# Weight slabs cast from DRAM to DRAM ahead of use, in an eight-core encoder trunk

## The diff under test

GpSimd still loads the first six mixer slabs straight into SBUF, and SyncE writes them back. Every other slab is cast by GpSimd from DRAM to DRAM, in the order of first use, into `f_keep` or `m_keep`. Four casts are issued behind the first two slabs, two behind each of the next four, and the rest follow with four in flight. SyncE loads all feed-forward slabs, and all mixer slabs past the sixth, from the copies; a load waits for the cast of its slab. The write-backs of feed-forward slabs are gone.

```diff
--- before.py
+++ after.py
@@ -13,6 +13,8 @@
 
 FRING = 3
 MRING = 2
+DIRECT = 6
+CASTS = 4
 RMS_EPS = 1e-6
 LN_EPS = 1e-5
 MASK = -1e30
@@ -348,7 +350,7 @@
         return w2d.rearrange("(j p) n -> p j n", p=128)[:, 8 * s:8 * s + 8, half * 512:(half + 1) * 512]
 
 
-    fplan, mplan = [], []
+    fplan, mplan, first_use = [], [], []
     mlps, mixers, norms = [], [], []
     for step in steps():
         name = step[0]
@@ -357,6 +359,7 @@
             mlps.append((g, l))
             fplan += [("up", l, s) for s in range(8)]
             fplan += [("down", l, half, s) for half in range(2) for s in range(4)]
+            first_use += fplan[-16:]
         if name == "mgain":
             g, l = step[1:]
             mixers.append((g, l))
@@ -364,8 +367,10 @@
                 mplan += [("in", l, s) for s in (2, 3, 0, 1)] + [("out", l, s) for s in range(2)]
             else:
                 mplan += [("q", l, s) for s in range(2)] + [("o", l, s) for s in range(2)]
+            first_use += mplan[-6 if l < 2 else -4:]
         if name == "k" and step[2] == 0:
             mplan += [("k", None, s) for s in range(2)] + [("v", None, s) for s in range(2)]
+            first_use += mplan[-4:]
         if name == "pchain" and step[2] == 0:
             norms.append(step[1])
     def weights(kind, l, *s):
@@ -377,11 +382,15 @@
         return panel(w2d, *s)
 
 
-    f_first = [key not in fplan[:i] for i, key in enumerate(fplan)]
-    m_first = [key not in mplan[:i] for i, key in enumerate(mplan)]
+
     f_kept, m_kept = list(dict.fromkeys(fplan)), list(dict.fromkeys(mplan))
     f_keep = nc.dram_tensor("f_keep", [len(f_kept), 128, 4096], BF16, kind="Internal").ap()
     m_keep = nc.dram_tensor("m_keep", [len(m_kept), 128, 4096], BF16, kind="Internal").ap()
+    casts = [key for key in dict.fromkeys(first_use) if key not in mplan[:DIRECT]]
+
+    def kept(key):
+
+        return f_keep[f_kept.index(key)] if key in f_kept else m_keep[m_kept.index(key)]
 
     norm_before = dict(zip(norms[1:], norms))
     mlp_before = dict(zip(mlps[1:], mlps))
@@ -399,9 +408,8 @@
 
         m_f = [sem(f"fslot_in{i}") for i in range(FRING)]
         m_m = [sem(f"mslot_in{i}") for i in range(MRING)]
-        m_fh = [sem(f"fslot_back{i}") for i in range(FRING)]
+        m_cast = [sem(f"cast{i}") for i in range(CASTS)]
         m_mh = [sem(f"mslot_back{i}") for i in range(MRING)]
-        m_fk = [sem(f"fslot_kept{i}") for i in range(FRING)]
         m_mk = [sem(f"mslot_kept{i}") for i in range(MRING)]
         m_x = [[sem(f"x_in{i}{t}") for t in range(4)] for i in range(2)]
         m_out = [[sem(f"out{i}{t}") for t in range(4)] for i in range(2)]
@@ -430,14 +438,14 @@
         d_sb, d_PT, d_on = mark("dve_sb"), mark("dve_PT"), mark("dve_on")
         block = es.enter_context(nc.Block())
 
-        def f_in(n):
-
-            turns = f_first[n % FRING:n + 1:FRING]
-            return (m_f[n % FRING], 16 * sum(turns)) if f_first[n] else (m_fh[n % FRING], 16 * (len(turns) - sum(turns)))
-
         def m_in(n):
-            turns = m_first[n % MRING:n + 1:MRING]
-            return (m_m[n % MRING], 16 * sum(turns)) if m_first[n] else (m_mh[n % MRING], 16 * (len(turns) - sum(turns)))
+
+            i, n0 = n % MRING, DIRECT // MRING
+            return (m_m[i], 16 * (n // MRING + 1)) if n < DIRECT else (m_mh[i], 16 * (n // MRING + 1 - n0))
+
+        def cast_done(key):
+            n = casts.index(key)
+            return m_cast[n % CASTS], 16 * (n // CASTS + 1)
 
         @block.sync
         def _(sp):
@@ -446,44 +454,37 @@
                 sp.dma_start(out=vF[:, l, :], in_=wsT_d[l]).then_inc(m_ws[l], 16)
             sp.dma_start(out=vF[:, 2, 0:128], in_=id_d[:, :]).then_inc(m_id, 16)
             sp.dma_start(out=vF[0:1, 3, 0:512], in_=hm_d[:, :]).then_inc(m_hm, 16)
-            f = m = 0
-
-            def keep_f():
-                nonlocal f
-                if f_first[f]:
-                    sp.wait_ge(*f_in(f))
-                    sp.dma_start(out=f_keep[f_kept.index(fplan[f])], in_=fslots[f % FRING][:, :, :].rearrange("p a b -> p (a b)")).then_inc(m_fk[f % FRING], 16)
-                f += 1
+            m = fl = 0
+            ml = DIRECT
 
             def keep_m():
                 nonlocal m
-                if m_first[m]:
+                if m < DIRECT:
                     sp.wait_ge(*m_in(m))
-                    sp.dma_start(out=m_keep[m_kept.index(mplan[m])], in_=mslots[m % MRING][:, :, :].rearrange("p a b -> p (a b)")).then_inc(m_mk[m % MRING], 16)
+                    sp.dma_start(out=kept(mplan[m]), in_=mslots[m % MRING][:, :, :].rearrange("p a b -> p (a b)")).then_inc(m_mk[m % MRING], 16)
                 m += 1
 
-            fl, ml = 0, 0
-
             def load_f(*last):
 
                 nonlocal fl
-                if fl < len(fplan) and not f_first[fl]:
-                    sp.wait_ge(*last)
-                    if f_first[fl - FRING]:
-                        sp.wait_ge(m_fk[fl % FRING], 16 * sum(f_first[fl % FRING:fl:FRING]))
-                    sp.dma_start(out=fslots[fl % FRING][:, :, :].rearrange("p a b -> p (a b)"), in_=f_keep[f_kept.index(fplan[fl])]).then_inc(m_fh[fl % FRING], 16)
+                if fl < len(fplan):
+                    if last:
+                        sp.wait_ge(*last)
+                    sp.wait_ge(*cast_done(fplan[fl]))
+                    sp.dma_start(out=fslots[fl % FRING][:, :, :].rearrange("p a b -> p (a b)"), in_=kept(fplan[fl])).then_inc(m_f[fl % FRING], 16)
                 fl += 1
 
             def load_m(*last):
                 nonlocal ml
-                if ml < len(mplan) and not m_first[ml]:
+                if ml < len(mplan):
                     sp.wait_ge(*last)
-                    if m_first[ml - MRING]:
-                        sp.wait_ge(m_mk[ml % MRING], 16 * sum(m_first[ml % MRING:ml:MRING]))
-                    sp.dma_start(out=mslots[ml % MRING][:, :, :].rearrange("p a b -> p (a b)"), in_=m_keep[m_kept.index(mplan[ml])]).then_inc(m_mh[ml % MRING], 16)
+                    if ml < DIRECT + MRING:
+                        sp.wait_ge(m_mk[ml % MRING], 16 * (DIRECT // MRING))
+                    if mplan[ml] in casts:
+                        sp.wait_ge(*cast_done(mplan[ml]))
+                    sp.dma_start(out=mslots[ml % MRING][:, :, :].rearrange("p a b -> p (a b)"), in_=kept(mplan[ml])).then_inc(m_mh[ml % MRING], 16)
                 ml += 1
 
-            fl, ml = FRING, MRING
             stored = {}
             for step in steps():
                 name, at = step[0], step[1:]
@@ -491,10 +492,14 @@
                     load_f(*p_up.at(*at[:3]))
                 if name == "down" and at[4:] == (3, 1):
                     load_f(*p_down.at(*at[:5]))
-                if name == "v" and at[3] == 3:
+                if name == "v" and at[3] == 3 and at[:2] != mixers[0]:
                     load_m(*p_v.at(*at))
                 if name == "u" and at[2] % 4 == 3:
-                    load_m(*p_u.at(*at))
+                    if at[:2] != mixers[0]:
+                        load_m(*p_u.at(*at))
+                    elif at[2] == 3:
+                        for _ in range(FRING):
+                            load_f()
                 if name == "k" and at[1] % 4 == 3:
                     load_m(*p_k.at(*at))
                 if name == "vv" and at[2] == 3:
@@ -504,8 +509,6 @@
                 if name == "out" and at[2] == 3:
                     load_m(*p_out.at(*at))
                     load_m(*p_out.at(*at))
-                if (name == "up" and at[2] % 4 == 0 and at[3] == 0) or (name == "down" and at[4:] == (0, 0)):
-                    keep_f()
                 if (name in ("v", "vv") and at[-1] == 0) or (name in ("k", "u", "q") and at[-1] % 4 == 0):
                     keep_m()
                 if name == "out" and at[2] == 0:
@@ -556,56 +559,35 @@
 
         @block.gpsimd
         def _(pool):
-            f = m = 0
-
-            def load_f():
-                nonlocal f
-                if f < len(fplan) and f_first[f]:
-                    if f >= FRING and f_first[f - FRING]:
-                        pool.wait_ge(m_fk[f % FRING], 16 * sum(f_first[f % FRING:f:FRING]))
-                    pool.dma_start(out=fslots[f % FRING][:, :, :], in_=weights(*fplan[f])).then_inc(m_f[f % FRING], 16)
-                f += 1
+            m = n = 0
 
             def load_m():
                 nonlocal m
-                if m < len(mplan) and m_first[m]:
-                    if m >= MRING and m_first[m - MRING]:
-                        pool.wait_ge(m_mk[m % MRING], 16 * sum(m_first[m % MRING:m:MRING]))
-                    pool.dma_start(out=mslots[m % MRING][:, :, :], in_=weights(*mplan[m])).then_inc(m_m[m % MRING], 16)
+                if m >= MRING:
+
+                    pool.wait_ge(m_mk[m % MRING], 16 * (m // MRING))
+                pool.dma_start(out=mslots[m % MRING][:, :, :], in_=weights(*mplan[m])).then_inc(m_m[m % MRING], 16)
                 m += 1
 
```

(49 more changed lines are left out.)

## What the kernel has to compute

```python
def reference(x, ...):
    h = x
    for layer in range(4):
        g = norm_g[layer]
        if layer < 2:
            m = gmlp_spatial_gating(rms_norm(h, g[0]), a_w_in[layer], ..., a_w_out[layer])
        else:
            if layer == 2:
                k_band, v_band, valid = shared_kv_band(h, kv_norm_g, w_k, w_v)
            m = chunk_band_attention(rms_norm(h, g[0]), b_w_q[layer - 2], b_rel_bias[layer - 2],
                                     b_w_o[layer - 2], k_band, v_band, valid)
        h = h + rms_norm(m, g[1])
        f = sq_relu_mlp(rms_norm(h, g[2]), w_up[layer], w_down[layer])
        h = h + rms_norm(f, g[3])
    return h
```

## The kernel as it stood

| | |
|---|---|
| time, median of 3 runs | 3978.04 us (3972.47 to 3981.83) |
| profiled execution | 3976.86 us, span of the slowest core 3975.3 us |
| spans of the 8 cores | 3952.6 to 3975.3 us |
| TensorE matmul busy | 3543.7 us (89%) |
| VectorE, ScalarE busy | 1894.8 us (48%), 1547.7 us (39%) |
| GpSimd's DMA queue (q0) | 92.28 MB, 17.8% of 16 engines |
| SyncE's DMA queue (q1) | 510.87 MB, 37.7% of 16 engines |
| slab from float32 w_up, w_down, issue to landing | median 19.3, 17.7 us |
| fslot from f_keep, write-back to f_keep | median 5.3, 11.3 us |

### One profiled run, no edit

One profiled execution on the slowest core, in us unless ns is written; L12 is line 12 of the kernel. 1 busy time (PEld: TensorE's weight loads), 2 busy tenths in 40 slices (PEclk: granted clock), 3 DMA queues, 4 the chain that ended last, 5 costly groups with the idle time before them and its releaser, 6 DMA issues.

```text
span 3975.3 us, 64016 instructions; the slowest of 8 cores (3952.6 to 3975.3 us)
## 1 busy us (share of the span) xinstructions
PE 3543.7 (89%) x21296; PEld 1743.4 (44%) x21296; DVE 1894.8 (48%) x4347; ACT 1547.7 (39%) x2876; POOL 77.4 (2%) x92
## 2 busy tenths in 40 slices
PE   3598979898897999899899999899999999998878
PEld 1243434344453445445344544444544554543533
DVE  2333334335364457546446644354644663842642
ACT  2223333333443245444435442334443544532431
POOL 0000000000000000000000000000000000000000
PEclk8799989999998999999999999999999999999579
DMA  9599689943638983778643254534354334343113
GB/s 182 125 211 220 180 178 216 226 164 122 145 97 186 211 215 102 159 192 164 213 145 136 102 180 151 177 122 149 100 172 160 121 113 148 108 160 133 52 39 132
DMA packets 181715, 607.24 MB, mean 153 GB/s; under 512 B 11403, under 2 KB 101771, under 8 KB 130198
## 3 DMA queue, kind: packets, MB, share of 16 engines
q1 hardware_dynamic: 89878, 510.87, 37.7%
q0 software_dynamic: 91520, 92.28, 17.8%
HBM read 594.72 MB, written 100.66 MB: 175 GB/s over the span
## 4 chain that ended last, share of the span: by engine, by line
PE 66%; DMA 12%; DVE 10%; issue 8%; ACT 3%; DVEq 1%; SPq 0%; ACTq 0%; POOL 0%; POOLq 0%
PE PS L629 18%; PE PS L648 18%; PE PS L663 17%; PE PS L784 3%; DMA f_keep<-fslot 3%; PE PS L774 3%; DMA fslot<-w_up 2%; DMA fslot<-w_down 2%; PE PS L794 2%; DVE L L1028 1%; PE PS L681 1%; DVE vF L1010 1%; DVE hnT L966 1%; DMA mslot<-a_w_out 1%; DMA hcur<-x 1%
## 5 line engine op out<-in xcount | busy, mean ns | idle before, releaser
L648 PE MATMUL PS<-hnT,fslot 128*128 128x512 bf16 x4608 | 1110.9, 386 | 87.7 <-DMA fslot<-w_up 56.0
L663 PE MATMUL PS<-fslot,hidT 128*128 128x512 bf16 x4608 | 1079.4, 382 | 21.1 <-DMA fslot<-w_down 20.6
L648 PEld LDWEIGHTS PS<-hnT,fslot 128*128 128x128 bf16 x4608 | 435.5, 99 | 626.0 <-issue 161.4
L663 PEld LDWEIGHTS PS<-fslot,hidT 128*128 128x128 bf16 x4608 | 428.1, 98 | 526.7 <-issue 68.6
L893 ACT ACTIVATE L<-L,stat 128x640 bf16<-128x640 f32 x512 | 423.8, 828 | 433.1 <-DVE stat L1028 414.3
L933 DVE TENSOR_TENSOR hidT<-rtmp 128x512 bf16<-128x512 bf16 x576 | 242.3, 424 | 720.0 <-ACT rtmp L826 704.4
L1028 DVE CUSTOM_DVE_ANT_0 L<-PS,L 128x640 f32<-128x640 f32 x512 | 421.6, 823 | 167.7 <-PE PS L777 108.3
L826 ACT ACTIVATE rtmp<-PS 128x512 bf16<-128x512 f32 x576 | 338.2, 590 | 268.3 <-PE PS L648 251.7
L629 PE MATMUL PS<-mslot,uT 128*128 128x512 bf16 x1152 | 273.2, 392 | 76.0 <-DMA mslot<-a_w_out 34.9
L629 PE MATMUL PS<-hnT,mslot 128*128 128x512 bf16 x1216 | 290.9, 388 | 29.1 <-DVE uT L969 17.8
L1035 DVE COPY L<-PS 128x640 bf16<-128x640 bf16 x512 | 250.8, 490 | 105.4 <-PE PS L794 98.8
(11 more groups left out here) (78 smaller groups left out, 2785.9 us busy)
## 6 DMA issues: line engine op xcount, KB each, us to landing
fslot<-f_keep SPq DMA_DIRECT2D x224, 1024.0 KB, 5.3
mslot<-m_keep SPq DMA_DIRECT2D x88, 1024.0 KB, 6.7
f_keep<-fslot SPq DMA_DIRECT2D x64, 1024.0 KB, 11.3
L<-rb SPq DMA_DIRECT2D x128, 320.0 KB, 3.1
fslot<-w_up POOLq DMA_DIRECT2D x32, 1024.0 KB, 19.3
fslot<-w_down POOLq DMA_DIRECT2D x32, 1024.0 KB, 17.7
m_keep<-mslot SPq DMA_DIRECT2D x24, 1024.0 KB, 10.4
gb<-norm_g SPq DMA_DIRECT2D x36, 512.0 KB, 7.3
```

The lines of the kernel that those rows point to most:

```text
L648: i = pe.matmul(bank(j % 4), lhsT=wf[:, kc, tcol(j % 4)], rhs=hnT[g % 2][:, kc, :], start=(kc == 0), stop=(kc == 7))
L663: i = pe.matmul(bank(t), lhsT=hidT[:, 8 * s + kk, tcol(t)], rhs=wf[:, kk, :], start=(s == 0 and kk == 0), stop=(s == 3 and kk == 7))
```

## A guess before measuring

Before about 1,900 us the kernel was taken to be bound by TensorE fed with weight slabs. From 3978 us, 90 us of gains, 30 us for the opening and 10 us for slower loads gave 3928 us, range 3880 to 3975 us.

## Timing with the edit

Change in run time: +3.0%.

The changed kernel takes 4123.09 us (median of 5 runs, 4085.96 to 4495.42) against 3978.04 us (3970.02 to 3981.83). In some executions the cores of one die ran at a lower clock, which stretches the median and the upper end; such executions are left out of every comparison, and such cores out of the views. The ratio is 1.0295, 95% interval 1.0244 to 1.0346. That is about 117 us lost (0.0295 x 3978), where about 50 us of gain were forecast. The profiled execution has spans of 4064.4 to 4084.3 us.

A forecast was written before the change was run, and what follows sets the result against it.

The forecast's parts named there:

- a first-use slab's write-back and late landing held TensorE back: Before about 1,900 us, first-use slabs must land from float32 and be written back before their buffer is free; gains total 90 us.
- 25, 12, 12 and 13 us: Gains forecast for the stretches at 173, 560, near 1250 and at 1656 us, which take first-use feed-forward slabs.
- The 18 us for part (1, 0): Gain forecast between 369 and 560 us, a slot that takes first-use mixer slabs: about 18 us.
- the opening costs 30 us: Casts ahead of direct slabs in GpSimd's queue land the last a_w_out slab 25 to 40 us later; 30 us taken.
- the casts cost 10 us beside SyncE's loads: Until roughly 1,100 us back-to-back casts slow SyncE's loads; with three feed-forward buffers, a loss of 10 us.
- 28 us of gain: About 18 us between 369 and 560 us, plus some 10 us for first-use attention slabs such as w_v.
- The conversion traffic stays: The change removes 64 feed-forward write-backs and moves casts out of the buffers' cycle, but leaves the conversion traffic; no separate size.
- casts end at about 1,100 us: After the opening, casts run back to back until roughly 1,100 us.
- The other side: Casts from eight cores saturate memory, SyncE's loads exceed 20 us (173-743 us), opening costs 60 us, total 4010 us; chance 0.10.

## Looking back

### Why the prediction was wrong

**The main cause.** In what follows a part is the feed-forward part of one (group, layer), from its first matmul to that of the next, and the opening is what lies ahead of the first. The change lets the casts of all slabs run as early as GpSimd can issue them, and the DMA engines are full until the last ones are done, at 1,332 us. TensorE runs at their pace until then. Moving the casts behind the opening's direct slabs changed nothing in the total (4082 and 4089 us). Holding each cast as well, until twelve feed-forward slabs before its use, brought the kernel from 1.0295 to 1.0042 times the time before, with the same casts, copies and loads. Leaving out 66 of the 82 casts, with the slow opening kept, gave 3965 us, 17 us less than the kernel before beside it. The sum agrees: up to part (1, 2) the two queues had 461 us more to do than before, against 334 us of engine time that had been idle, and the part began 144 us late.

**That a first-use slab's write-back and late landing held TensorE back: right, but the sum of it by luck.** The forecast gave 25, 12, 12 and 13 us, 62 us, for the four parts with first-use feed-forward slabs. They took 9.6, 14.4, 26.5 and 10.6 us less, 61 us together; only the total agrees. With 66 casts left out they took 25, 27, 27 and 10 us less, 89 us, so the casts beside them cost some 28 us of the gain. The 18 us for part (1, 0), read from 369 to 560 us, weren't there: even with those casts left out it took 165.0 us against 166.5 us. One reading was off as well: TensorE's longest waits by name in the kernel before weren't those for w_up, 56.0 us in all, but for ScalarE's result `hs`, 65.9 us.

**That the opening costs 30 us: the term was mis-sized, it was 88 us.** The first feed-forward matmul came at 261.9 us instead of 173.7 us. The mechanism was the one forecast, direct slabs behind casts in GpSimd's queue. But ten casts stand ahead of the sixth direct slab, and at the 8.3 us that the forecast took for one they are 83 us, not 30. TensorE got that slab at 201 us, where it had landed at 111 us. A slab cost somewhat more besides: GpSimd's queue held the engines for 829 us for its 88 slabs, 9.4 us each. Three waits of TensorE for such slabs follow one another (47.3, 32.8 and 46.4 us), since each direct slab is asked for only when the slab in its buffer is used and written back. Yet the total doesn't pay for the opening alone: with all casts behind the direct slabs the first feed-forward matmul came at 152.4 us, and the kernel still took 4082 us.

**That the casts cost 10 us beside SyncE's loads: this is the step that failed.** For the parts (1, 0), (1, 1) and (2, 0) the forecast had 28 us of gain; they took 20.4, 21.6 and 38.2 us more, 80 us together. With the 28 us that didn't come the term is some 108 us, not 10. By another way, leaving out 66 casts took the kernel from some 4,090 to 3965 us. "The conversion traffic stays" was true of the bytes and wrong of the time: 34 slabs were moved ahead of 1,371 us, into parts whose DMA share had been 0.48 to 0.71, and the packets of both queues grew longer besides. Three buffers didn't make up for it: in part (1, 0) TensorE waited 18.8 us for feed-forward slabs. In (1, 1) and (2, 0), where SyncE's feed-forward loads landed in 12.6 us instead of 6.1 us, it waited 0.5 us for them, but 31.1 us for the slabs of the two mixer buffers (14.7 us to land), and in (2, 0) 22.0 us instead of 5.4 us for VectorE, which waited 21.5 us for bias tiles (11.4 us to land instead of 3.1 us). Another 18 us in these two parts are the matmuls themselves, at a granted clock of 0.92 and 0.91 instead of 0.95 and 0.98. The engine time that the casts ask for up to a point of the program was never set against what was free.

**That casts end at about 1,100 us:** the last one landed at 1,332 us, at 14 to 18 us per slab, because SyncE's queue takes a good part of the engines while it has work. In the stretch from 262 to 445 us GpSimd's queue held 55.0% and SyncE's 47.0% (the shares are rough to a few per cent). The Trainium skill, "DMA: Bandwidth & Descriptors", section "Queues, rings and completion order", says that each DMA engine takes turns between the queues that have work for it, packet by packet. No run here shows the order of the turns: the shares depend as well on how long each queue had work, and GpSimd's packets were 10,917 to SyncE's 4,092.

**The other side** was named, with the mechanism right in the main, all DMA filled by casts, but priced at 4010 us and given one chance in ten. It is the outcome, at some 4,090 us, with the opening at 88 us instead of 60 us and SyncE's feed-forward loads landing in 15.9 us (median, part (0, 0)), not in over 20 us. The warning was in numbers at hand: 88 slabs at 8 us are 704 us, and SyncE's queue held the engines for 459 us up to part (1, 2), 1,163 of 1,226 us together, which leaves no room for a slower packet or an uneven spell.

**What stays open.** Why the packets are slower isn't settled. In the stretch from 162 to 262 us of the changed kernel SyncE's queue held only 14.1% of the engines, GpSimd's 87.6% with 9,809 packets, 143 ns each, so it isn't the other queue alone. It isn't the write to DRAM alone either: with the casts held, in parts (1, 1) and (2, 0), where both queues together held 68% of the engines, GpSimd's packets took 116 ns, against 113 ns for loads to SBUF in the same parts of the kernel before. As far as these stretches show, it takes casts to DRAM and full engines together: 148 ns in these parts of the changed kernel, but 124 ns for loads to SBUF at full engines, in the kernel before from 560 to 743 us. The Trainium skill, "HBM Reference", section "Specifications (TRN2)", gives about 358 GB/s to each core of a pair when both stream. An estimate from the queues' totals for 0 to 1371 us, with 184.6 MB read and 86 MB written by GpSimd's queue and 156 MB moved by SyncE's, is 311 GB/s. The same estimate for the kernel before from 560 to 743 us, 31.5 MB read by GpSimd's queue and 23.4 MB moved by SyncE's, is 300 GB/s, so the number of bytes alone doesn't explain the slower packets. The kernel with held casts still falls 73 us back between 151 and 583 us, at a DMA share of 1.01 or more, where with only 16 casts behind the direct slabs it was 11 us; whether another order of the casts would save some of this is open, since moving two of them, the one order tried there, gave a ratio of 1.0023 (0.9996 to 1.0049), not to be told from 1.0042.

### What to carry to other kernels

Work taken off a buffer's cycle and run ahead isn't free if it uses an engine that the rest needs: add up, for each point of the program, what the DMA engines have to do by then and what they had idle. When it doesn't fit, hold the early work until shortly before its use; its order at the start can then matter again, as it did by 76 us with 66 casts left out. When the DMA share stands at 1.0, look at what waits for every buffer, and not only for the deepest: here two parts lost 31 us on two mixer buffers and 0.5 us on three feed-forward ones.

### What the hardware showed that wasn't expected

- A cast from DRAM to DRAM costs the engines more than one to SBUF only when they are full: 145 ns per packet of GpSimd's queue up to 1,371 us against 123 ns to SBUF in the kernel before, 9.4 against 8.0 us per slab, but 116 against 113 ns where the two queues held 68 and 50% of the engines. SyncE's packets were longer beside the early casts too, 324 against 288 ns in the mean.
- GpSimd stops at the issue itself once about three slabs are outstanding: in the changed kernel the fourth transfer went out at 26.47 us, 22.10 us after the third, with no wait of the program in between. Casts allowed four in flight were never four at once, and took 42 to 45 us (medians) from issue to landing.
- With full DMA engines, moving the casts behind the direct slabs brought the first feed-forward part 110 us forward and left the end where it was (4082 and 4089 us).
